# The neighbours' block of a hybrid layer folded into the second prompt block, latent late copies on VectorE alone, and an earlier request of the last block's x

**Trace summary.** How to read it: one execution, slowest core, us unless ns; L and a number is a source line. 1 busy time by engine, 2 the same in 40 slices (tenths; PEclk the granted TensorE clock), 3 DMA queues, 4 the chain that set the end, 5 groups by cost and what they waited for, 6 DMA issues and landing times.

```text
span 3092.1 us, 67788 instructions; the slowest of 8 cores (3063.0 to 3092.1 us)
## 1 busy us (share of the span) xinstructions
PE 2706.6 (88%) x23626; PEld 1501.2 (49%) x23626; DVE 1399.3 (45%) x3401; ACT 1794.5 (58%) x2632; POOL 545.2 (18%) x1082
## 2 busy tenths in 40 slices
PE   1798998898369999998999997999998999996998
PEld 1344544443235556545555544555654555553443
DVE  1454625546235552354552254554234555234654
ACT  2233425443228887638888736888754888753222
POOL 3333413223120010130000121000013111001111
PEclk9899999999579999999999999999999999998999
DMA  9999799897992232651332462233364224234453
GB/s 184 195 193 219 169 251 198 214 221 169 229 217 95 97 135 90 192 203 62 108 119 93 146 225 91 96 108 107 101 230 149 81 98 140 94 120 174 150 202 115
DMA packets 183980, 469.99 MB, mean 152 GB/s; under 512 B 18488, under 2 KB 103256, under 8 KB 159840
## 3 DMA queue, kind: packets, MB, share of 16 engines
q1 hardware_dynamic: 120176, 415.85, 42.1%
q0 software_dynamic: 63472, 49.81, 13.0%
HBM read 447.09 MB, written 88.77 MB: 173 GB/s over the span
## 4 chain that ended last, share of the span: by engine, by line
PE 68%; issue 8%; DVE 6%; ACT 5%; DMA 5%; SPq 4%; POOL 3%; another core or an unknown queue 1%; DVEq 0%; POOLq 0%; ACTq 0%
PE B L694 15%; PE B L766 10%; PE S L678 9%; PE B L383 7%; PE S L383 7%; PE B L841 5%; PE S L389 4%; PE B L389 4%; ACT pTf L1056 3%; PE S L766 2%; DMA h2f<-w_ada 2%; DMA ring<-Wscr 1%; SPq L2149 1%; POOL st L1862 1%; PE B L823 1%
## 5 line engine op out<-in xcount | busy, mean ns | idle before, releaser
L1056 ACT ACTIVATE pTf<-S 128x1024 bf16<-128x1024 f32 x1184 | 1145.9, 1024 | 184.4 <-PE S L678 182.5
L694 PE MATMUL B<-KV,pTf 128*128 128x129 bf16 x9216 | 636.5, 222 | 0.9 <-DVE ovt L1563 0.5
L694 PEld LDWEIGHTS B<-KV,pTf 128*128 128x128 bf16 x9216 | 535.9, 98 | 125.6 <-issue 125.5
L766 PE MATMUL B<-h2f,ring 128*128 128x512 bf16 x1760 | 443.8, 382 | 22.9 <-DVE z L1708 21.4
L678 PE MATMUL S<-qT,KV 64*128 64x256 bf16 x4608 | 384.4, 276 | 86.4 <-ACT pTf L1056 69.7
L1860 POOL TENSOR_SCALAR st<-st 128x1 f32<-128x1 f32 x348 | 88.5, 254 | 1458.3 <-DVE ovt L1486 1124.8
L678 PEld LDWEIGHTS S<-qT,KV 64*128 64x128 bf16 x4608 | 164.7, 95 | 365.9 <-issue 341.5
L766 PEld LDWEIGHTS B<-h2f,ring 128*128 128x128 bf16 x1760 | 158.1, 98 | 156.0 <-issue 27.0
L383 PE MATMUL B<-hT,ring 128*128 128x512 bf16 (+1 forms) x1000 | 222.8, 376 | 10.2 <-DMA ring<-Wscr 9.1
L1862 POOL TENSOR_TENSOR st<-st,mhalf 128x1 f32<-128x1 f32 x348 | 222.2, 639 | 52.2 <-POOL st L1860 1.1
L383 PE MATMUL S<-hT,ring 128*128 128x512 bf16 (+1 forms) x888 | 191.6, 374 | 6.8 <-ACT hT L960 6.8
(11 more groups left out here) (243 smaller groups left out, 3255.2 us busy)
## 6 DMA issues: line engine op xcount, KB each, us to landing
ring<-Wscr SPq DMA_DIRECT2D x180, 1024.0 KB, 6.7
KV<-Vscr SPq DMA_DIRECT2D x96, 390.0 KB, 4.0
KV<-Kscr SPq DMA_DIRECT2D x96, 384.0 KB, 3.3
xb<-xs SPq DMA_DIRECT2D x66, 512.0 KB, 11.3
X1scr<-xb SPq DMA_DIRECT2D x24, 512.0 KB, 10.2
xb<-X1scr SPq DMA_DIRECT2D x24, 512.0 KB, 7.0
Wscr<-w_up POOLq DMA_DIRECT2D x22, 512.0 KB, 22.9
Vscr<-KV SPq DMA_DIRECT2D x9, 1040.0 KB, 24.3
```

The lines of the kernel that those rows point to most:

```text
L694: j = e.matmul(out=PB[4 + s][:, mm * 129:(mm + 1) * 129], lhsT=pT[(a0 + i) % 4][:, mm, kt * Tq + s * 128:kt * Tq + s * 128 + 128], rhs=V, ...
L766: i = e.matmul(out=out, lhsT=wv[:, kc, col * 128:(col + 1) * 128], rhs=src[:, kc], start=(kc == 0), stop=(kc == 7))
L1056: e.activation(out=pT[x % 4][:, :, 0:2 * Tq], in_=S[x % 2][:, :].rearrange("p (m c) -> p m c", m=2)[:, :, 0:2 * Tq], func=AF.Exp, scale=0. ...
```

**Timings so far.**

| | before |
|---|---|
| time, median of 3 | 3094.36 us (3089.9 to 3423.15) |
| profiled execution | 3094.02 us, span 3092.1 us |
| PE busy | 2706.6 us (88%) |
| DVE, ACT, POOL busy | 1399.3 (45%), 1794.5 (58%), 545.2 (18%) us |
| DMA moved | 469.99 MB, mean 152 GB/s |

**Task.**

```python
def token_mixers(h, ctx_k, ctx_v, rope, p, lam_init):
    proj = h @ p["w_in"]
    u, va, q, k, v, ga, gb = jnp.split(proj, IN_SPLITS, axis=-1)
    a = chunk_gmlp(jax.nn.gelu(u), rmsnorm(jax.nn.gelu(va), p["g_sgu"]), p["w_s"], p["b_s"])
    ...
    o = diff_attention(q, k, v_all, lam)          # latent: 4096 own keys and 512 cached
    b = (rmsnorm(o, p["g_subln"]) * (1.0 - lam_init)).reshape(B, T, D_B)
    merged = jax.nn.sigmoid(ga) * (a @ p["w_a"]) + jax.nn.sigmoid(gb) * (b @ p["w_b"])
    return merged @ p["w_o"], k_own, v

def conv_ffn(h, p):
    a, g = jnp.split(h @ p["w_up"], 2, axis=-1)
    a = lax.conv_general_dilated(a, p["conv_w"][:, None, :], window_strides=(1,), padding=((1, 1),), ...) + p["conv_b"]
    return (jax.nn.gelu(a) * g) @ p["w_down"]

def trunk_layer(x, cond, ctx_k, ctx_v, rope, p, lam_init):
    h = rmsnorm(x, p["g_pre_mix"]) * (1 + sc1) + sh1
    mix, k_own, v_own = token_mixers(h, ctx_k, ctx_v, rope, p, lam_init)
    x = x + g1 * rmsnorm(mix, p["g_post_mix"])
    h = rmsnorm(x, p["g_pre_ffn"]) * (1 + sc2) + sh2
    return x + g2 * rmsnorm(conv_ffn(h, p), p["g_post_ffn"]), k_own, v_own
```

**Change tried.**

- The neighbours' block is no block of its own any more. Its two rows are columns (`0:128:127`) beside P1's: after each of P1's weight groups for u, the gates, w_a and w_b, `beside` multiplies two columns with the same weights; v and w_o take one more tile. Their second norm is a late tile of P1 ("nb").
- S0 follows P1 directly, so P1's four late tiles are finished in S0's attention. The first four key and value pieces are loaded in P1's merge.
- Late tiles that are finished during a latent block's attention are copied by DVE alone; before, every other one was ACT's.
- In the last block x is requested at the start of merge instead of after the last output product.
- Weight conversions that were issued in the neighbours' block are issued at the head steps of latent attention.

The diff, cut:

```diff
@@ -222,7 +234,6 @@
     for p in range(2):
         r = slice(p * T, (p + 1) * T)
         mix.append(dict(kind="p", T=T, nt=4, ci=0, f=p, hi=p, src=xp[r, :], y=yp[r, :], nk=nk[r, :], nv=nv[r, :], nsub=2, Tq=256, nst=1))
-    mix.append(dict(kind="nb", T=128, nt=1, ci=1, src=xs[2048:2176, :], roff=2048, nsub=0, Tq=128, nst=18))
     for i in range(4):
         r = slice(i * T, (i + 1) * T)
         mix.append(dict(kind="s", T=T, nt=4, ci=1, f=2 + i, hi=i % 2, src=xs[r, :], roff=i * T, y=ys[r, :], nsub=2, Tq=256, nst=18))
...
+    def rows(t):
+
+        return (["nb"] if t is P1 else []) + list(range(t["nt"]))
+
     def parts(t):
-        return FFN_PARTS + 2 + mix[t["m"] - 1]["nt"]
+        return FFN_PARTS + 2 + len(rows(mix[t["m"] - 1]))
 
     def due(t, i):
         return min(parts(t), parts(t) * (i + 1) // (len(t["steps"]) - EARLY))
...
         return xs[S1T[j] * T:(S1T[j] + 1) * T, :]
 
-    OC = NBT["F0"]
+    OC = S0["F0"]
     NP = NH * 2
     GATES = [(g, name, key, blk) for g in range(2) for name, key in (("ga", 8), ("gb", 10)) for blk in range(4)]
...
+
+    def turns(key, nt, alone):
+        for s in range(nt):
+            owner.append("xTd" if alone or len(owner) % 2 == 0 else "xTa")
+        uend[key] = len(owner)
+
+    turns(("pre", 0), NT * NS1 + NT, False)
     for m, t in enumerate(mix):
         if m:
-            u += mix[m - 1]["nt"]
-            uend["h2", m - 1] = u
+            turns(("h2", m - 1), len(rows(mix[m - 1])), t["fill"] is not None)
         if m + 1 < len(mix):
-            u += mix[m + 1]["nt"]
-            uend["pre", m + 1] = u
-    uend["h2", 6] = u + NT
+            turns(("pre", m + 1), mix[m + 1]["nt"], False)
+    turns(("h2", LAST), NT, False)
+
+    def done_by(name, u):
+        return owner[:u].count(name)
 
 
     conv_order = [("in", g) for g in (0, 1, 8, 10, 9, 11)]
...
             wdone(i, "p_u", w.at("u"))
+            if t is P1:
+                w.wait_ge("nq", 4)
+                beside(wv, i, hTn[:, :, 0:128:127], 8, bank, "npx", NS1 + 2)
             ticks["in", 0, m] = w.at("tick")
             if late and not t["fill"]:
                 for s in range(late["nt"]):
...
                 tok(wv, s, pb, hT).then_inc(sem["p_v"], 1)
+            if t is P1:
+                k = n("v")
+                pb = bank(("v", k), "tv", k + 1)
+                tok(wv, 0, pb, hTn).then_inc(sem["p_v"], 1)
             wdone(i, "p_v", w.at("v"))
             ticks["in", 1, m] = w.at("tick")
             if t is P0:
...
+                    if g and t is P1:
+                        pb = bank(("nb", n("nb")), "nd", 7)
+                        for b in range(4):
+                            i = e.matmul(out=pb[:, 2 * b:2 * b + 2], lhsT=vgn[:, b * 128:(b + 1) * 128], rhs=wsT[:, b, 0:128:127], start=True, stop=True)
+                        i.then_inc(sem["p_nq"], 1)
                     if t is P0:
                         (nvalues if g else nscores)(NS1)
                     wv, i = wload(("in", 4 + g))
...
+                if t is P1:
+                    nturn()
+
+        def beside(wv, i, src, nkc, place, name, val):
+
+            n("tick")
+            x = n("nb")
+            pb = place(("nb", x), name, val)
+            for b in range(4):
+                for kc in range(nkc):
+                    j = e.matmul(out=pb[:, 2 * b:2 * b + 2], lhsT=wv[:, kc, b * 128:(b + 1) * 128], rhs=src[:, kc], start=(kc == 0), stop=(kc == nkc - 1))
+            j.then_inc(sem["p_nq"], 1)
+            wdone(i, "p_nq", x + 2)
 
         def cached():
 
...
                 if blk == 3:
                     wdone(i, "p_" + name, w.at(name))
+                    if t is P1:
+                        beside(wv, i, hTn[:, :, 0:128:127], 8, fbank, "npx", NS1 + 1 + w.at("nb"))
                 yield
 
         def prompt_attention(t):
...
                 wdone(i, "p_wa", w.at("wa"))
+                if t is P1:
+                    w.wait_ge("nd", 8)
+                    beside(wv, i, aTn, 4, bank, "nd", 11 + 3 * g)
                 if g == 0:
                     for q in range(NP - 2, NP):
                         turn(t, q)
...
                 wdone(i, "p_wb", w.at("wb"))
+                if t is P1:
+                    beside(wv, i, bTn, 8, bank, "nd", 12 + 3 * g)
             ticks["pre", nxt["m"]] = w.at("tick")
             for s in range(half, nxt["nt"]):
                 trans()
...
             w.wait_ge("mT", 8 * (m + 1))
-            for s in range(t["nt"]):
+            if t is P1:
+                w.wait_ge("nd", 16)
+            for s in rows(t):
                 for g in range(2):
                     k = n("mo")
                     pb = bank(("mo", k), "mog", k + 1)
-                    tok(wo[g][0], s, pb, mT).then_inc(sem["p_mo"], 1)
+                    if s == "nb":
+                        n("tick")
+                        for kc in range(8):
+                            i = e.matmul(out=pb[0:2, :], lhsT=mTn[:, kc, :], rhs=wo[g][0][:, kc, :], start=(kc == 0), stop=(kc == 7))
+                        i.then_inc(sem["p_mo"], 1)
+                    else:
+                        tok(wo[g][0], s, pb, mT).then_inc(sem["p_mo"], 1)
             for g in range(2):
                 wdone(wo[g][1], "p_mo", w.at("mo"))
             ticks["mo", m] = w.at("tick")
...
             e.activation(out=gbuf[name, g][:, blk, :], in_=PB[psb[name, k]], func=AF.Tanh, scale=0.5).then_inc(sem[name], 1)
+            if t is P1 and blk == 3:
+                y = n("ng")
+                w.wait_ge("p_nq", 4 + y)
+                e.activation(out=nbs[:, 16 + 8 * y:24 + 8 * y], in_=PB[psb["nb", 2 + y]][:, 0:8], func=AF.Tanh, scale=0.5).then_inc(sem["npx"], 1)
 
         def prompt_attention(t):
             for i in range(NP + 1):
...
             late = mix[t["m"] - 1]
-            for s in range(late["nt"]):
-                h2_evac(late, s)
+            for s in rows(late):
+                if s != "nb":
+                    h2_evac(late, s)
+                else:
+                    n("xT")
                 yield
             for h in range(2):
                 yield
...
                                       in_=PB[psb["vt", 8 * NS1 + k]].rearrange("p (h e) -> p h e", h=4)).then_inc(sem["vp"], 1)
-            if t["kind"] == "nb":
-                mixing(t, range(4))
+                if t is P1:
+                    neighbours_turned()
+
+        def neighbours_mixed():
+
+            w.wait_ge("p_nq", 3)
+            for b in range(4):
+                i = e.scalar_tensor_tensor(out=tmn[:, b, :], in0=PB[psb["nb", 1]][:, 2 * b:2 * b + 2], scalar=gsg[:, b:b + 1], in1=bsb[:, b, 0:128:127],
+                                           op0=ALU.mult, op1=ALU.add)
+            i.then_inc(sem["nd"], 1)
+            w.wait_ge("nd", 7)
+            w.wait_ge("npx", NS1 + 2)
+            e.scalar_tensor_tensor(out=nbb[:, 0:8], in0=nbs[:, 8:16], scalar=0.5, in1=nbs[:, 0:8], op0=ALU.mult, op1=ALU.mult).then_inc(sem["nd"], 1)
+            for c in range(2):
+                w.wait_ge("nr", c + 1)
+                e.scalar_tensor_tensor(out=bo[c][0:8, :], in0=nbo[:, 1, c, :], scalar=st[0:8, 126 + c:127 + c], in1=gsb[0:8, :], op0=ALU.mult,
+                                       op1=ALU.mult).then_inc(sem["nd"], 1)
+            n("Q")
+
+        def neighbours_turned():
+
+            Q = n("bt")
+            w.wait_ge("bt", Q + 1)
+            for c in range(2):
+                i = e.tensor_copy(out=bTn[:, :, c], in_=PT[psb["bt", Q]][:, c, 0:8])
+            i.then_inc(sem["bT"], 1)
+
+        def neighbours_gated(g, x):
+
+            v = nbs[:, 16 + 16 * g + 8 * x:24 + 16 * g + 8 * x]
+            y = 6 + 2 * g + x
+            w.wait_ge("p_nq", y + 2)
+            w.wait_ge("npx", NS1 + 3 + 2 * g + x)
+            e.scalar_tensor_tensor(out=v, in0=v, scalar=1.0, in1=PB[psb["nb", y]][:, 0:8], op0=ALU.add, op1=ALU.mult).then_inc(sem["nd"], 1)
+            if x:
+                w.wait_ge("nd", 12 + 3 * g)
+                e.tensor_tensor(out=nbb[:, 24 + 8 * g:32 + 8 * g], in0=nbs[:, 16 + 16 * g:24 + 16 * g], in1=v, op=ALU.add).then_inc(sem["nd"], 1)
 
         def mixing(t, chans):
             Tn, nt = t["T"], t["nt"]
...
             N = len(t["steps"])
-            if t["kind"] == "nb":
-                for _ in range(4):
-                    spread()
-                return nroots()
             lagP = 2 if t["kind"] != "p" else 0
             f = filler(t) if t["fill"] else None
             done = 0
@@ -1968,7 +2095,7 @@
                         if F >= 4:
                             w.wait_ge("bo", F - 3)
                         root(st[:, c + 3:c + 4], st[:, c + 4:c + 5], 128, EPS, "frs")
-                    if x // nst % 4 == 0:
+                    if x // nst % 4 == 0 or t["kind"] == "s":
                         spread()
                 if f:
                     while done < due(t, i):
@@ -1977,7 +2104,7 @@
 
         def filler(t):
             late = mix[t["m"] - 1]
```

(93 more changed lines are left out.)

183 lines of the change are left out of this document (99 added, 84 removed).

**Estimate beforehand.** Around the change neither prompt nor latent work was taken to keep TensorE busy, mostly for waits around the neighbours' block. Terms -95 + 13 + 5 + 10 - 6 - 13 = -86 us, rounded to -82, gave 3012 us, 8 in 10 between 2988 and 3045.

**Outcome.** Run time went down by 4.7%.

| | before | after |
|---|---|---|
| time, median | 3098.05 us | 2953.6 us |
| profiled execution | 3094.02 us, span 3092.1 | span 2948.5 us |
| PE, ACT busy | 2706.6, 1794.5 us | 2674.3, 1765.3 us |
| DMA moved | 469.99 MB | 457.40 MB |

The ratio is 0.9534 (95% interval 0.9511 to 0.9558), 144 us less. That is outside the predicted range of 2988 to 3045. In one of the four executions of each kernel some cores were granted a lower clock and took longer (3423.15 and 3199.56 us); ratios and stage times are of the others, whose medians are 3094.36 and 2953.58 us.

A forecast was written before the change was run, and what follows sets the result against it.

The forecast's parts named there:

- the deleted block: Between the second prompt's last output product (767 us) and the first latent query projection (862): the 95 us go.
- the price of ScalarE's late copies: In the latent attentions ScalarE loses the late copies, 0.47 us apiece, of which 6 us were counted as gain.
- the latent block's opening: First latent block's start, 44 us at DMA share 1.06: key/value pieces, x loads and moved conversions beside it add 10 us.
- Four more late tiles in the first latent attention: Four late transposes move into the first latent attention and cost about 5 us.
- The two rows' products: In the second prompt: 256 two-column matmuls, about 7 us, and 24 of full width, about 6 us, come back.
- The sooner request of x: Last block: most of the 16.8 us that PE waits behind the x request goes, 13 us.
- the stretch from 767 to 906 us bound by its 31 MB: Rival: DMA traffic limits there; removing 11 MB leaves some 90 of 139 us, end near 3050; no separate chance.
- the moved conversions hold GpSimd: Rival, ahead of attention's roots: 30 us each, seven would be 210 us, ending near 3135 us; no separate chance.

**Why the prediction was wrong in size, though right in direction.**

The measured change is 144 us, from 3098 to 2954 (ratio 0.9534, interval 0.9511 to 0.9558); 86 were added up and 82 forecast. The largest term, the deleted block, had the right cause and nearly the right size. The step that failed is the price of ScalarE's late copies, 6 us where about 40 came; the term for the latent block's opening, 10 us lost where 1 was gained, failed too.

**The main cause of the 144 us: the neighbours' block is off the path.** Between the second prompt's last output product and the first latent projection lay 100.2 us, median of the cores; after the change the one begins where the other ends. From the prompt's first score product to the first latent one it now takes 150.4 us instead of 239.5: 89.1 us, the largest part of the gain. The forecast deleted 95 us, as it took the products at 862 us for the latent block's query projection. They are the neighbours' own output product (they read `qT`, which holds the merge, and the projections from `hT` start at 867), so 5 us of the block were counted as the latent block's.

It is not one wait that was taken away. With the block kept and only its four weight conversions issued later, GpSimd was not held any more and the stretch still took 228.9 us: PE waited 5.9 us for the block's two roots instead of 35.7, and then 30.4 us for the next weights instead of 7.4. With a quarter of the block's weight bytes as well it took 213.6 us, and with whole loads but the keys and values issued behind the weights 224.7. None of these gives more than 26 of the 89 us. So it took the removal of the whole block: its own loads, the loads due for the next block and small products that cover none of them. How the wait of 30.4 us divides among the traffic stays open; the trace shows that the awaited load was issued 23 us after the first of the requests for keys, values and x that stood ahead of it, and landed 24.7 us later.

**"I add 10 us" for the latent block's opening had the wrong sign.** It was argued that the moved loads and conversions beside it would slow it. From the first latent projection to the first latent score it took 38.6 us before and 37.4 after (medians), about 11 us better than the term. Its products take 27.8 us in both, and PE then waits for the last move of q, 10.9 us before and 9.6 after. The forecast read the full DMA, at a share of 1.06, as a rate that more loads would have to share: in the kernel after the share was 1.15, and 252 GB/s passed instead of 201. What raised the rate was not isolated.

**"0.47 us apiece, of which I count 6 us" is the step that failed.** The copies of the late tiles (transposes of the previous block that a latent attention finishes) by ScalarE (ACT), 0.47 us each and eight to a tile, were priced at ACT's own copying time. Moving them to VectorE was worth 39.7 us in the four attentions when it was done alone in the kernel before (ratio 0.9857, interval 0.9833 to 0.9882); undoing it alone in the changed kernel gave back 46.9 us there (3002.78 us in all). That is 5.7 us for each of seven tiles and 5.9 for each of eight. The price is not only the copy but its place in ACT's order. PE transposes a late tile between products; ACT stood 4.3 us waiting for that transpose, copied for 2.9 us, and then ran the exponentials that had been ready to start; PE, out of scores buffers, stood another 4.2 us. In the second latent block PE's waits on the exponentials in the first steps sum up to 11.6 us before,

```profile
PE S L678 <- ACT pTf L1056: 11.6, 6, 4.2
ACT h2f L960 <- PE B L371: 8.1, 2, 4.3
```

and to 2.6 us after. The first steps took 24 us instead of 36, and the other 349 us of that attention did not change. Besides the 9 us of waits, PE was busy for 18.8 us instead of 23.2 in those steps, as its mean granted clock was 0.93 and not 0.76. The pair of rows is in the trace of the kernel before. The Trainium skill, TensorE: Matmul & The Clock Gate, in its section Architectural detail: the array is 16× 32×32, not 1× 128×128, states that the queue of ScalarE is strictly first in, first out; the trace agrees, as the exponentials started right when the copies had ended. The first latent attention had one such tile before the change and became 5.6 us shorter when VectorE copied it.

**Four more late tiles in the first latent attention, 5 us forecast, cost nothing that shows.** With five late tiles that attention takes 368.8 us, and with one, also copied by VectorE, 369.4.

**The two rows' products, 13 us forecast, cost about 12.** The prompt's attention became 5.1 us longer (47.8 to 52.9), the way from its last score product to the end of its output product 6.3 us (53.3 to 59.6), and the way from the first prompt's last score product to the second's first 1.1 us (132.8 to 133.9).

**The sooner request of x, 13 us forecast, was 14.** Alone in the kernel before it took the tail from 340.7 to 326.3 us (ratio 0.9955, interval 0.9934 to 0.9976).

**What was not forecast at all:** the three merges between latent attentions became 6.1 us longer in sum (99.4, 99.8, 99.5 to 102.3, 100.6, 101.9). It is not the DVE copies, the request of x or the later conversions, each of which alone left them at 99.3 to 100.2; with the DVE copies undone in the changed kernel they stay longer (101.9, 101.0, 101.8). The cause is open.

The rivals of the forecast did not come. The one had the stretch from 767 to 906 us bound by its 31 MB, with some 90 of its 139 us left; 37 are left. The other had the moved conversions hold GpSimd ahead of the latent attentions' roots. With the conversions alone moved, the four attentions took 375.3, 382.2, 402.4 and 381.8 us, within 0.5 of what they were. Its price did not add up either: 210 us on top of 3012 are 3222, not 3135.

**What to carry to other kernels.**

An operation on an engine that works in order can cost more than its own time when it waits for another engine and holds up what stands behind it: here 5.7 us a tile, where the copy took 2.9 and ACT's wait before it 4.3. Look up what else is queued on the engine that is near its limit, and give such operations to the engine with slack, even if its own busy time then grows. For a stage with little work and many loads, price its removal by the whole stretch, and do not expect that taking away the first wait in its chain gives that wait back: here 23 of 30 us came back as the next wait. Check by the operands of a product whose it is before a stretch is cut there. Read the first steps of a repeated stage in windows of their own: an average over a long attention hides a third of its start.

**What was not expected of the hardware.**

- A load of 256 KB landed as late as larger ones in the same 100 us (18.2 us, where 512 KB of x took 22.9 and the 1 MB loads 10.2, all medians): with the DMA share at 0.87 to 1.07 there, the time to landing did not go by the size of the load.
- The DMA share of a stretch did not tell its rate: 201 GB/s passed at a share of 1.06 and 252 at 1.15 in the openings of the first latent block before and after.
- Freeing GpSimd from a held conversion (roots done at 794 instead of 819 us) moved the first latent score by only 10.6 us of the 35.7 that PE had idled.
- PE's mean granted clock was 0.76 in the first 36 us of the second latent attention with the shared tiles, a mixture of its two levels of 1.2 and 2.4 GHz, with PE busy for 23.2 of the 36 us; it was 0.93 in the first 24 us without them, with PE busy for 18.8, and 0.99 in the rest of both.
